# Combining stage of a one-core encoder layer: half the frames' loads moved into the stage before, frame products issued ahead

## The chip, the cores and the metric

The kernel runs on one core of a Trainium2 chip, in one launch. A core has a matrix engine (TensorE, "PE" in the trace; "PEld" is its load of the stationary operand), three engines for elementwise work (VectorE "DVE", ScalarE "ACT", GpSimd "POOL"), a fifth engine (SyncE, "SP") that here only issues transfers, and 16 DMA engines that carry all transfers. The metric is device time of one execution in microseconds (us); lower is better. Times are medians of several executions.

## The reference

One layer of a streaming encoder over 2048 prompt frames and 32 frames of a running stream, 1024 numbers each, all in float32. Mixers (a recurrence, attention, an output projection) give `x`; what matters here is the end of the layer:

```python
x = layer_norm(ALPHA * x + m, lp['ln1_g'], lp['ln1_b'])
x = layer_norm(ALPHA * x + grouped_moe(x, router_w, router_b, lp['e_w1'], lp['e_w3'], lp['e_w2']),
               lp['ln2_g'], lp['ln2_b'])
```

`grouped_moe` sends each frame to 2 of 32 experts and adds their two results, each times a gate. So the last step is, for every frame with normed row h and its experts' rows y0 and y1: `layer_norm(ALPHA * h + gate0 * y0 + gate1 * y1)`.

## The kernel before

The kernel is a row of stages, each a block in which all five engines run a program of their own; engines meet at a stage's end. Within a stage they wait for each other by semaphores that count up. The last three stages are `mix` (it writes h to device memory as `scratch_h` and works out the routing), `experts` and `combine`.

**`experts`** goes through 48 blocks of 128 gathered rows. In each, TensorE forms two products with the weights w1 and w3 ("h1", "h3"; tile `e_H`) and one with w2 (`e_Y`); a block is made of two halves that may belong to different experts, so each weight has a "first" place and a "second" one. SyncE loads the weights one block ahead. A load whose expert is already there is skipped by a condition (`cond=fresh`), but its semaphore still counts. The second place of w1 is the tile `rows_in`, that of w3 is `shared1`; the two first places of w1 are the first 16 slices of the tile `fy`. The tile `shared0` is not used in this stage. SyncE issues the loads of block 1 and the first w2 of block 0 ahead of its loop (`first_row(1, 1, "w1", "w3")`, `first_row(0, 0, "w2")`), and the rest as the products free the places. The results are stored to `scratch_ypad`.

**`combine`** goes through 17 tiles of 128 frames (the last has 32). `t` is the tile, `s = t % 4` its place:

- SyncE loads the tile's frames h (128x1024, 0.52 MB) into `z_h[s]`, four tiles ahead: the load of tile t+4 waits for the sum of tile t (`load`), and behind it in SyncE's queue stands the store of tile t (`store`). Between the first loads stand those of the norm's gain and offset (0.52 MB each).
- GpSimd gathers the experts' rows by two indirect transfers of 0.52 MB for a tile into `z_y[s]`, four tiles ahead (`gather`). Its queue for a tile is: gather of tile t+4 (after the sum of tile t), then, after VectorE's multiplication by the gain, the addition of the offset to half of the columns.
- TensorE adds up in PSUM (`Z[s]`), half of the columns at a time: the frame product (stationary `scaled` = ALPHA times the identity, moving h; L3170) and two experts' products (stationary `diag` = gate times the identity, moving y; L3175). A float32 product of 128x512 is two records in the trace, so a tile has 4 records of L3170 and 8 of L3175. The first frame product of a tile waits for its frames, and from tile 4 on for ScalarE's read of the same place of PSUM four tiles back ("norm"); the experts' products wait for the gates and the gathered rows.
- VectorE takes mean and variance from PSUM (L3230, L3232, L3233), ScalarE the root, VectorE its inverse and the shift (L3237, L3238), ScalarE writes the normed row to `z_z` (L3196), and VectorE (one tile behind: `finish`, L3223 and L3224) and GpSimd (L3157) apply gain and offset. ScalarE also makes the `diag` tiles (L3188), two tiles ahead.

The order of each engine's work is that of the Python code; nothing is scheduled. The functions that the change touches, and what calls them, with the profile's line numbers:

Of the kernel before, what the change touches and what calls it, by code (L numbers as in the profile page):

```python
# [12 lines left out]
P = 128  # L13
D = 1024
# [5 lines left out]
TILES = NT + 1  # L20
# [16 lines left out]
BLOCKS = HALF_BLOCKS // 2  # L37
# [2781 lines left out]
def experts(nc, io, keep):  # L2819

    with ExitStack() as ctx:  # L2821
# [20 lines left out]
        a = sb("e_a", [P, DE])  # L2842
# [13 lines left out]
        pe = Steps(sem("e_pe_steps"), ["h1", "h3"])  # L2856
# [23 lines left out]
        @block.sync  # L2880
        def _(sp):
            first_row, second_row = expert_loads(sp, io, keep)

            def body(b, s, last=False):
                if not last:
                    sp.wait_ge(*pe.after("h1", b))
                    second_row(b + 1, "w1")
                    sp.wait_ge(*pe.after("h3", b))
                    second_row(b + 1, "w3")
                sp.wait_ge(*ype.after("y1", b - 1))  # L2890
                second_row(b, "w2")
                if not last:
                    first_row(b + 1, 1 - s, "w2")

            def ahead(b, s):
                sp.wait_ge(*pe.after("h3", b - 2))
                hold(sp, sp_held)
                first_row(b, s, "w1", "w3")

            first_row(1, 1, "w1", "w3")  # L2900
            first_row(0, 0, "w2")
            with sp.Fori(0, PAIRED - 1) as j:
                for s in (0, 1):
                    body(2 * j + s, s)
                    ahead(2 * j + s + 2, s)
            body(BLOCKS - 2, 0)
            body(BLOCKS - 1, 1, last=True)

        @block.gpsimd
# [161 lines left out]
def combine(nc, io, keep):  # L3071

    with ExitStack() as ctx:  # L3073
        def sb(name, shape, dt=F32):
            return ctx.enter_context(nc.sbuf_tensor(name, shape, dt))

        def sem(name):
            return ctx.enter_context(nc.semaphore(name))


        SLOTS = 4
        Z = [ctx.enter_context(nc.psum_tensor(f"z_Z{s}", [P, D], F32)) for s in range(SLOTS)]
        gain, offset = sb("z_gain", [P, D]), sb("z_offset", [P, D])
        h = sb("z_h", [P, SLOTS, D])
        y = sb("z_y", [P, SLOTS, 2, D])
        scaled = sb("z_scaled", [P, P])
        diag = sb("z_diag", [P, SLOTS, 2, P])
# [1 line left out]
        stats, mv, std = sb("z_stats", [P, SLOTS, 2, 6]), sb("z_mv", [P, SLOTS, 5]), sb("z_std", [P, SLOTS])  # L3089
        weights_loaded = sem("z_weights_loaded")  # L3090
        scaled_made = sem("z_scaled_made")
        h_loaded = [sem(f"z_h_loaded{s}") for s in range(SLOTS)]
        y_loaded = [sem(f"z_y_loaded{s}") for s in range(SLOTS)]
        stored = [sem(f"z_stored{s}") for s in range(SLOTS)]
        pe = Steps(sem("z_pe_steps"), ["sum"])
# [6 lines left out]
        HALF = D // 2  # L3102
# [4 lines left out]
        @block.sync  # L3107
        def _(sp):
            def load(t):
                s, _ = turn(t)  # L3110
                if t >= SLOTS:
                    sp.wait_ge(*pe.after("sum", t - SLOTS))
                sp.dma_start(h[:, s, :], io["h"][t * P:(t + 1) * P, :]).then_inc(h_loaded[s], 16)

            def store(t):
                s, _ = turn(t)
                sp.wait_ge(*pool.after("out", t))
                sp.wait_ge(*done.after("out", t))
                dst = io["y_sample"][0] if t == NT else io["y_prompt"][0, t * P:(t + 1) * P, :]
                sp.dma_start(dst, z[0:NEW if t == NT else P, s, :]).then_inc(stored[s], 16)  # L3120

            load(0)
            load(1)
            sp.dma_start(gain[:, :], io["ln2_g"].broadcast_to([P, D])).then_inc(weights_loaded, 16)
            sp.dma_start(offset[:, :], io["ln2_b"].broadcast_to([P, D])).then_inc(weights_loaded, 16)
            load(2)
            load(3)
            for t in range(TILES):
                if t + SLOTS < TILES:
                    load(t + SLOTS)  # L3130
                store(t)
            for s in range(SLOTS):
                sp.wait_ge(stored[s], 16 * len(range(s, TILES, SLOTS)))
# [25 lines left out]
        @block.tensor  # L3159
        def _(eng):  # L3160
            pe.begin(eng)
            eng.wait_ge(scaled_made, 1)
            for t in range(TILES):
                s, n = turn(t)
                eng.wait_ge(h_loaded[s], 16 * (n + 1))
                if t >= SLOTS:
                    eng.wait_ge(*act.after("norm", t - SLOTS))
                for half in (0, 1):
                    at = slice(half * HALF, (half + 1) * HALF)
                    eng.matmul(Z[s][:, at], scaled[:, :], h[:, s, at], start=True, stop=False)  # L3170
                    if half == 0:
                        eng.wait_ge(*diags.after("diag", t))
                        eng.wait_ge(y_loaded[s], 32 * (n + 1))
                    for i in (0, 1):
                        mm = eng.matmul(Z[s][:, at], diag[:, s, i, :], y[:, s, i, at], start=False, stop=(i == 1))  # L3175
                mm.then_inc(*pe.done("sum"))

        @block.scalar
        def _(eng):
# [63 lines left out]
def build(nc, io):  # L3243

    with ExitStack() as ctx:
# [9 lines left out]
        with ExitStack() as inner:  # L3255
# [8 lines left out]
            for name, shape in (("c_q", [P, PAIRS, NEW]), ("c_knew", [P, PAIRS, NEW]), ("c_negc", [HEADS, NEW]),  # L3264
# [16 lines left out]
                                      for n in ("w1", "w3", "w2")}  # L3281
            keep["e_second_loaded"] = {n: inner.enter_context(nc.semaphore(f"e_{n}_second_loaded"))
                                       for n in ("w1", "w3", "w2")}
            mix(nc, io, keep)
            experts(nc, io, keep)
        combine(nc, io, keep)


# [37 lines left out]
```

## Time and profile before

| | us |
|---|---|
| median of 3 executions | 3716.58 |
| lowest, highest | 3716.42, 3720.50 |
| the profiled execution | 3715.63 |
| its span in the trace | 3713.8 |
| `experts`, about | 2478 to 3596 |
| `combine`, about | 3600 to 3714 |

The profiled execution took 1.8 us more than its span, and 0.95 us less than the median. Times in the trace count from the span's start. An engine's row gives its start, its length, the line of the kernel, the operation and the tiles (`out<-in`), and in brackets how long the engine had been idle and what ended the wait. TensorE's granted clock is given as a share of full speed: 1.00 is 2.4 GHz, 0.50 is 1.2 GHz.

### The profile page before, as it was taken

How to read it: one execution, taken by the hardware profiler on the slowest of the kernel's cores; microseconds unless marked ns; L12 is line 12 of the kernel's file. 1: busy time of each engine (PE TensorE's matmuls, PEld its weight loads, DVE VectorE, ACT ScalarE, POOL GpSimd, SP SyncE). 2: the span in 40 equal slices, each digit the busy share in tenths (PEclk: the TensorE clock that was granted, in tenths of full speed). 3: DMA queues.
4: the chain of work that ended last, by engine and by line, in shares of the span. 5: the costliest groups of instructions: out<-in, count | busy, mean ns of one | idle time of the engine just before them, and what ended most of it. 6: DMA issues, size and time to landing. Idle time of an engine off the chain costs nothing. (4 is left out here: it accounts for less than half of the span.)

```text
span 3713.8 us, 76830 instructions
## 1 busy us (share of the span) xinstructions
PE 3556.3 (96%) x30173; PEld 2169.6 (58%) x30174; DVE 1616.7 (44%) x3567; ACT 964.4 (26%) x1798; POOL 230.0 (6%) x350
## 2 busy tenths in 40 slices
PE   9999979999999999979999999969999999999988
PEld 5555558988989888855555655543333333333333
DVE  1222226676767676767777435541111111111118
ACT  3333323333333333335555311110000000000003
POOL 0000010000000000011110000000000000000005
PEclk9999989999999999989999999979999999999999
DMA  6222230000000000022011522246657576643437
GB/s 230 77 80 88 79 86 8 11 19 11 19 11 19 11 19 11 15 87 61 15 47 55 205 82 102 81 160 258 247 233 291 202 291 264 251 186 136 166 118 303
DMA packets 146576, 430.56 MB, mean 116 GB/s; under 512 B 30713, under 2 KB 78977, under 8 KB 134017
## 3 DMA queue, kind: packets, MB, share of 16 engines
q1 hardware_dynamic: 127776, 359.27, 26.2%
q0 software_dynamic: 11616, 42.21, 3.2%
q10 hardware_dynamic: 6912, 25.17, 1.8%
q8 instruction: 206, 3.38, 0.4%
q14 instruction: 66, 0.53, 0.1%
HBM read 750.99 MB, written 78.27 MB: 223 GB/s over the span
## 5 line engine op out<-in xcount | busy, mean ns | idle before, releaser
L794 PE MATMUL rp_pa<-r_xT,w_rwkv 128*128 128x128 f32 x3808 | 479.5, 280 | 10.7 <-DMA r_xT<-scratch_xT 10.7
L307 PE MATMUL fp<-f_w,f_xT 128*128 128x411 f32 (+1 forms) x1360 | 483.8, 511 | 3.2 <-issue 3.2
L794 PEld LDWEIGHTS rp_pa<-r_xT,w_rwkv 128*128 128x128 f32 x3808 | 445.6, 192 | 37.9 <-issue 26.8
L307 PEld LDWEIGHTS fp<-f_w,f_xT 128*128 128x128 f32 x1360 | 253.7, 190 | 200.7 <-issue 200.7
L2951 PE MATMUL e_H<-rows_in,e_xT 128*64 128x512 f32 x768 | 345.0, 603 | 18.1 <-DMA rows_in<-in_moe_w 16.5
L2952 PE MATMUL e_H<-fy,e_xT 128*64 x768 | 344.9, 603 | 0.0
L2970 PE MATMUL e_Y<-e_w,e_gT 128*64 128x512 f32 x768 | 339.8, 595 | 1.0 <-DMA e_w<-in_moe_w 1.0
L2951 PE MATMUL e_H<-shared,e_xT 128*64 128x512 f32 x768 | 339.8, 595 | 0.0
L2952 PE MATMUL e_H<-e_w,e_xT 128*64 x768 | 339.8, 595 | 0.0
L2971 PE MATMUL e_Y<-e_w,e_gT 128*64 x768 | 339.8, 595 | 0.0
L2951 PEld LDWEIGHTS e_H<-rows_in,e_xT 128*64 128x64 f32 x768 | 106.5, 139 | 235.9 <-issue 212.8
L2951 PEld LDWEIGHTS e_H<-shared,e_xT 128*64 128x64 f32 x768 | 101.3, 137 | 197.0 <-issue 191.4
L2970 PEld LDWEIGHTS e_Y<-e_w,e_gT 128*64 128x64 f32 x768 | 101.3, 137 | 196.7 <-issue 189.6
L3048 DVE COPY e_gT<-e_GT 128x512 f32<-128x512 f32 x48 | 33.2, 691 | 343.3 <-PE e_GT L2959 343.3
L1838 ACT ACTIVATE a_z<-a_z,a_low 128x1024 f32<-128x1024 f32 (+4 forms) x192 | 171.1, 895 | 7.5 <-DVE a_inv L1895 4.2
L3060 DVE TENSOR_TENSOR e_g<-e_a,e_H 128x512 f32<-128x512 f32 x48 | 33.0, 687 | 312.4 <-PE e_H L2952 312.4
L3053 DVE COPY e_y<-e_Y 128x512 f32<-128x512 f32 x48 | 33.2, 691 | 307.2 <-PE e_Y L2971 307.2
L1396 DVE COPY_PREDICATED r_XT<-r_mask,rp_cb 128x512 f32<-128x512 int32 (+1 forms) x85 | 57.2, 673 | 232.2 <-PE rp_cb L920 224.9
L3021 ACT ACTIVATE e_a<-e_H 128x512 f32<-128x512 f32 x48 | 28.7, 597 | 483.0 <-PE e_H L2952 483.0
L1777 PE MATMUL a_turned<-ident,a_z 128*128 128x128 f32 x1088 | 150.6, 280 | 1.8 <-ACT a_pT L1821 1.8
L1791 PE MATMUL a_oT<-a_pT,a_v 128*64 128x256 f32 (+1 forms) x1152 | 149.6, 381 | 2.6 <-issue 2.6
L1777 PEld LDWEIGHTS a_turned<-ident,a_z 128*128 128x128 f32 x1088 | 118.4, 141 | 40.8 <-issue 24.0
(441 smaller groups left out, 5566.4 us busy)
## 6 DMA issues: line engine op xcount, KB each, us to landing
e_w<-in_moe_w SPq DMA_DIRECT2D x144, 2048.0 KB
fy<-in_moe_w SPq DMA_DIRECT2D x48, 2048.0 KB
rows_in<-in_moe_w SPq DMA_DIRECT2D x48, 2048.0 KB
shared<-in_moe_w SPq DMA_DIRECT2D x48, 2048.0 KB
scratch_ypad<-e_y ACTq DMA_DIRECT2D x48, 512.0 KB, 2.7
scratch_xT<-f_xT SPq DMA_DIRECT2D x17, 512.0 KB, 5.5
r_xT<-scratch_xT SPq DMA_DIRECT2D x17, 512.0 KB, 3.7
scratch_h<-m_h SPq DMA_DIRECT2D x17, 512.0 KB, 2.6
```

What stands on the lines that cost most here:

```text
L307: mm = eng.matmul(A[n][:, 0:width], xT[:, t % 2, k, :], w[:, k, CUTS[n]:CUTS[n + 1]], start=(k == 0), stop=(k == KD - 1))
L794: mm = eng.matmul(pre_bank(bank)[:, f * P:(f + 1) * P], w[:, d, (i + f) * P:(i + f + 1) * P], xT[:, slot, d, :], start=(d == 0), stop=(d = ...
L1396: eng.copy_predicated(XT[:, :, :, lo:C], each(mask[:, 1, n - 1, lo:C], lo), eight(CB)[:, :, :, lo:C])\
L1777: mm = eng.transpose(turned[n % 3][:, (2 * e + tt) * P:(2 * e + tt + 1) * P], cols(b, tt, e, i * P, P), ident)
L1791: mm = eng.matmul(oT[rows, first:2 * P], v[:, i, rows], pT[:, r, e * 2 * P + first:(e + 1) * 2 * P], start=(i == 0), stop=(i == 2 * b + 1))
L1838: eng.activation(cols(b, tt, e, a, m), cols(b, tt, e, a, m), ACT.Exp, bias=lowest, scale=-1.0, accum_out=total[:, s, h, 2 * tt + e:2 * tt ...
L2951: eng.matmul(out[lower, :], xT[:, s, k, lower], second_of[w][:, k, :], start=on, stop=off)
L2952: mm = eng.matmul(out[upper, :], xT[:, s, k, upper], first_of[w][:, bass.ds(place, 1), k, :], start=on, stop=off)
L2970: eng.matmul(Y[half][lower, :], gT[:, k, lower], second_of["w2"][:, k, at], start=on, stop=off)
L2971: mm = eng.matmul(Y[half][upper, :], gT[:, k, upper], first_of["w2"][:, bass.ds(place, 1), k, at], start=on, stop=off)
L3048: eng.tensor_copy(gT[:, :, :], GT[:, :].rearrange("p (k t) -> p k t", k=KE)).then_inc(*ydve.done("gT"))
L3053: eng.tensor_copy(y[:, s, 512:D], Y[1][:, :]).then_inc(*ydve.done("y1"))
```

## The change

The frames get eight places in place of four: four slices of `shared0` (tiles 0 to 3, 8 to 11, 16) and four pairs of slices of `fy` (tiles 4 to 7, 12 to 15). The frames of tiles 0 to 3 are loaded at the beginning of `experts`, ahead of SyncE's loop, and those of tiles 4 to 7 in its last block, once product h1 of block 47 has read w1 out of `fy`. In `combine` the loads of tiles 8 to 16 are left, each after the sum of eight tiles back. TensorE's products are put in another order: the frame products of tiles 0 to 3 first, and from tile 4 on each tile's frame products stand two tiles ahead of its experts' products. The first frame product waits until both loads that count on its semaphore (tiles t and t+4) have landed.

```diff
@@ experts, SyncE @@
             first_row(1, 1, "w1", "w3")
             first_row(0, 0, "w2")
+            def frames(*tiles):
+                for t in tiles:
+                    sp.dma_start(keep["z_h"][t], io["h"][t * P:(t + 1) * P, :]).then_inc(keep["z_h_loaded"][t % 4], 16)
+
+            frames(0, 1, 2, 3)
             with sp.Fori(0, PAIRED - 1) as j:
...
             body(BLOCKS - 2, 0)
+            sp.wait_ge(*pe.after("h1", BLOCKS - 1))
+            frames(4, 5, 6, 7)
             body(BLOCKS - 1, 1, last=True)
@@ combine @@
-        h = sb("z_h", [P, SLOTS, D])
+        h = keep["z_h"]
...
-        h_loaded = [sem(f"z_h_loaded{s}") for s in range(SLOTS)]
+        h_loaded = keep["z_h_loaded"]
@@ combine, SyncE @@
             def load(t):
                 s, _ = turn(t)
-                if t >= SLOTS:
-                    sp.wait_ge(*pe.after("sum", t - SLOTS))
-                sp.dma_start(h[:, s, :], io["h"][t * P:(t + 1) * P, :]).then_inc(h_loaded[s], 16)
+                sp.wait_ge(*pe.after("sum", t - 2 * SLOTS))
+                sp.dma_start(h[t % (2 * SLOTS)], io["h"][t * P:(t + 1) * P, :]).then_inc(h_loaded[s], 16)
...
-            load(0)
-            load(1)
             sp.dma_start(gain[:, :], io["ln2_g"].broadcast_to([P, D])).then_inc(weights_loaded, 16)
             sp.dma_start(offset[:, :], io["ln2_b"].broadcast_to([P, D])).then_inc(weights_loaded, 16)
-            load(2)
-            load(3)
             for t in range(TILES):
-                if t + SLOTS < TILES:
-                    load(t + SLOTS)
+                if t + 2 * SLOTS < TILES:
+                    load(t + 2 * SLOTS)
                 store(t)
@@ combine, TensorE @@
-            for t in range(TILES):
+
+            def frame(t):
                 s, n = turn(t)
-                eng.wait_ge(h_loaded[s], 16 * (n + 1))
+                eng.wait_ge(h_loaded[s], 16 * max(n + 1, 2))
                 if t >= SLOTS:
                     eng.wait_ge(*act.after("norm", t - SLOTS))
                 for half in (0, 1):
                     at = slice(half * HALF, (half + 1) * HALF)
-                    eng.matmul(Z[s][:, at], scaled[:, :], h[:, s, at], start=True, stop=False)
-                    if half == 0:
-                        eng.wait_ge(*diags.after("diag", t))
-                        eng.wait_ge(y_loaded[s], 32 * (n + 1))
+                    eng.matmul(Z[s][:, at], scaled[:, :], h[t % (2 * SLOTS)][:, at], start=True, stop=False)
+
+            def experts_rows(t):
+                s, n = turn(t)
+                eng.wait_ge(*diags.after("diag", t))
+                eng.wait_ge(y_loaded[s], 32 * (n + 1))
+                for half in (0, 1):
+                    at = slice(half * HALF, (half + 1) * HALF)
                     for i in (0, 1):
                         mm = eng.matmul(Z[s][:, at], diag[:, s, i, :], y[:, s, i, at], start=False, stop=(i == 1))
                 mm.then_inc(*pe.done("sum"))
+
+            for t in range(SLOTS):
+                frame(t)
+            for t in range(TILES):
+                experts_rows(t)
+                if SLOTS <= t + 2 < TILES:
+                    frame(t + 2)
@@ build @@
+            keep["z_h"] = [keep["shared"][0][:, t, :] for t in range(4)]
+            keep["z_h"] += [keep["fy"][:, 2 * t:2 * t + 2, :].rearrange("p a b -> p (a b)") for t in range(4)]
+            keep["z_h_loaded"] = [inner.enter_context(nc.semaphore(f"z_h_loaded{p}")) for p in range(4)]
             mix(nc, io, keep)
             experts(nc, io, keep)
-        combine(nc, io, keep)
+            combine(nc, io, keep)
```

TensorE at the start of `combine`, before: frame products (`z_h,z_scaled`) and experts' products (`z_y,z_diag`) by halves, here tiles 0 and 1; `Z0` is the place in PSUM.

```order
L3170 MATMUL z_Z0<-z_h,z_scaled 128x512
L3175 MATMUL z_Z0<-z_y,z_diag 128x512 x2
L3170 MATMUL z_Z0<-z_h,z_scaled 128x512
L3175 MATMUL z_Z0<-z_y,z_diag 128x512 x2
L3170 MATMUL z_Z1<-z_h,z_scaled 128x512
L3175 MATMUL z_Z1<-z_y,z_diag 128x512 x2
```

The same place of the changed kernel, whose frames are read from `shared0` and `fy`:

```order
L3175 MATMUL z_Z0<-shared0,z_scaled 128x512 x2
L3175 MATMUL z_Z1<-shared0,z_scaled 128x512 x2
L3175 MATMUL z_Z2<-shared0,z_scaled 128x512 x2
L3175 MATMUL z_Z3<-shared0,z_scaled 128x512 x2
L3184 MATMUL z_Z0<-z_y,z_diag 128x512 x4
L3184 MATMUL z_Z1<-z_y,z_diag 128x512 x4
L3184 MATMUL z_Z2<-z_y,z_diag 128x512 x4
L3175 MATMUL z_Z0<-fy,z_scaled 128x512 x2
L3184 MATMUL z_Z3<-z_y,z_diag 128x512 x4
L3175 MATMUL z_Z1<-fy,z_scaled 128x512 x2
```

All eight frame products of tiles 0 to 3 moved ahead of the first experts' product; from tile 4 on the frame products of t+2 stand behind the experts' products of t.

SyncE at the start of `experts`, before: the first w2 of block 0, then the loop, whose first load is the second w1 of block 1.

```order
L2292 DMA e_w2<-in_moe_w2 128x4096
L2902 UNCONDITIONAL_BRANCH
L2902 ISA
L2297 ISA [waits e_pe_steps]
L2297 TENSOR_LOAD block_info
L2297 ISA x2
```

And the same place of the changed kernel:

```order
L2292 DMA e_w2<-in_moe_w2 128x4096
L2906 DMA shared0<-scratch_h 128x1024 x4
L2909 UNCONDITIONAL_BRANCH
L2909 ISA
L2297 ISA [waits e_pe_steps]
L2297 TENSOR_LOAD block_info
```

Four loads of frames moved in front of the wait for h1 of block 0; nothing else of that queue moved.

## Rows read from the trace of the kernel before

**Rows 1.** Chain that ended last, within `combine`: start, length (us), what.

```profile
3601.93 10.26 DMA z_y<-scratch_ypad,row
...
3612.32 3.75 PE z_Z L3175 x4
...
3617.32 1.72 PE z_Z L3175 x4
3619.03 0.86 PE z_Z L3170 x2
...
3701.64 1.31 DVE z_stats L3230 x2
```

**Rows 2.** Groups by line and shape, 3600 to 3714: count, busy, mean ns, idle before.

```profile
L3175 PE MATMUL z_Z<-z_y,z_diag 128*128 128x512 f32 x136 | 65.9, 607 | 6.9 <-DMA z_y<-scratch_ypad,row 6.9
L3170 PE MATMUL z_Z<-z_h,z_scaled 128*128 128x512 f32 x68 | 36.2, 614 | 7.5 <-DMA z_h<-scratch_h 7.5
```

**Rows 3.** Stretches of `combine`: each engine's busy us (instructions), PEclk, DMA share, GB/s.

```profile
3599.60:3600.30 0.70, 0.00 (x0) 0.00 (x0) 0.23 (x1) 0.34 (x2) 0.00 (x0) 0.54 0.00 0
3612.30:3616.70 4.40, 4.38 (x5) 1.84 (x6) 0.00 (x0) 0.00 (x0) 0.00 (x0) 0.50 1.03 419
3640.00:3690.00 50.00, 50.00 (x118) 22.00 (x117) 44.78 (x80) 19.16 (x40) 36.14 (x30) 1.00 1.02 407
```

**Rows 4.** Timeline at the start of `combine`: start, length, engine, line, operation.

```profile
3599.79 0.82 SPq L3113 DMA_DIRECT2D z_h<-scratch_h  x2
...
3600.03 0.23 DVE L3213 TENSOR_SCALAR z_scaled<-ident 128x128 f32<-128x128 f32 x1 [3.47 <-PEq L2821]
...
3600.66 0.42 SPq L3124 DMA_DIRECT2D z_gain<-in_ln_g  x1
```

**Rows 5.** Tile z_h, issue to landing: the second load (issued 3600.2).

```profile
DMA to landing us min/median/max: 4.6/4.6/4.6
```

**Rows 6.** Tile z_y, issue to landing: gathers of 3600.6, 3601.9, 3604.5, 3681.9 (slowest later).

```profile
DMA to landing us min/median/max: 8.6/8.6/8.6
...
DMA to landing us min/median/max: 10.3/10.3/10.3
...
DMA to landing us min/median/max: 12.5/12.5/12.5
...
DMA to landing us min/median/max: 9.7/9.7/9.7
```

**Rows 7.** Timeline of one tile's cycle in `combine`, VectorE, ScalarE and GpSimd.

```profile
3624.22 1.30 DVE L3230 BATCH_NORM_STATS2 z_stats<-z_Z 128x6 f32<-128x512 f32 x2 [2.72 <-PE z_Z L3175]
...
3625.86 1.22 DVE L3223 TENSOR_TENSOR z_z<-z_z,z_gain 128x1024 f32<-128x1024 f32 x1
...
3627.17 1.76 POOL L3157 TENSOR_TENSOR z_z<-z_z,z_offset 128x512 f32<-128x512 f32 x1 [4.99 <-DVE z_z L3223]
...
3627.91 1.03 DVE L3238 SCALAR_TENSOR_TENSOR z_mv<-z_mv 128x1 f32<-128x1 f32 x1
...
3628.98 1.20 ACT L3196 ACTIVATE z_z<-z_Z,z_mv 128x1024 f32<-128x1024 f32 x1 [2.80 <-DVE z_mv L3238]
...
3629.37 1.30 DVE L3230 BATCH_NORM_STATS2 z_stats<-z_Z 128x6 f32<-128x512 f32 x2 [0.43 <-PE z_Z L3175]
...
3630.40 0.99 POOL L3145 DMA_INDIRECT z_y<-scratch_ypad,row  x1 [0.30 <-issue]
```

**Rows 8.** Start of `experts`, timeline: SyncE's second w1 of block 1; TensorE's h1 of block 1.

```profile
2492.97 0.08 SPq L2299 DMA_DIRECT2D rows_in<-in_moe_w  x1
...
2500.07 0.61 PE L2951 MATMUL e_H<-rows_in,e_xT 128*64 128x512 f32 x1 [0.83 <-ACT e_xT L3008]
```

**Rows 9.** Stretches at the start and in the last block of `experts`, columns as in rows 3.

```profile
2484.00:2494.00 10.00, 10.00 (x42) 4.87 (x40) 0.00 (x0) 0.60 (x1) 0.00 (x0) 0.85 1.01 420
2495.00:2499.60 4.60, 4.24 (x24) 2.14 (x20) 1.01 (x2) 0.58 (x1) 0.11 (x1) 1.00 0.01 3
...
3574.00:3578.00 4.00, 4.00 (x22) 1.33 (x20) 0.00 (x0) 0.00 (x0) 0.00 (x0) 1.00 0.01 4
```

## The prediction, made before the changed kernel was run

> **What bounds the kernel now.** The change touches the last stage and the loads ahead of it, so I read the last 114 us. The chain of waits first: from 3612.32 it is TensorE without a break until the statistics of tile 16 at 3701.64, experts' products and frame products in turn [rows 1]. Ahead of that it is one transfer: the second gather of tile 0, issued at 3601.93 and landed at 3612.19. Behind TensorE comes a tail of VectorE and GpSimd that begins with those statistics; its last product ended at 3701.62, 0.02 us ahead of them. The table of stretches shows the three things that lie close together while the tiles run: TensorE busy all the time, VectorE 44.8 us of 50, and the DMA engines' busy share at 1.02 with 407 GB/s [rows 3]. So TensorE is the bound of the tiles, but not by much. The groups by line give TensorE's work: 136 and 68 records, 12 for each of 17 tiles, and its only two waits, 7.5 us for the first frames and 6.9 us for the first gathered rows [rows 2]. At full clock four records take 1.72 us and two take 0.86 us, 0.43 us each, so a tile costs 5.15 us, its frame part 1.72 and its experts' part 3.43 [rows 1]. The first five records ran at half clock (3612.3 to 3616.7, clock 0.50 [rows 3]); 0.86 us apart, they cost about 2.1 us more than at full clock.
>
> What idles is plain: between 3600.3 and 3612.3 TensorE ran two records, and waited for transfers.
>
> **The change part by part.**
>
> *TensorE's start.* The first frame products now need only the scaled identity (ready at 3600.26 [rows 4]) and frames that landed during `experts`. They start at 3600.3. Sixteen records (four tiles) run there. The clock is down at that time (0.54 in 3599.6 to 3600.3 [rows 3]), as in the kernel before when its long run began, so I charge the same ramp: 4.4 us at half clock (5 records), then 11 records at 0.43, 4.7 us. Frame products end at 3609.4.
>
> *The first gather.* Does it land by then? Before, it shared the DMA engines with two loads of frames, gain and offset and two more loads of frames. In the changed kernel gain and offset are issued first, where the first two loads of frames stood (from 3599.79 [rows 4]), and nothing of SyncE's queue follows. The second of those landed 4.6 us after its issue at 3600.2, at 3604.8 [rows 5]; from then on the gathers have the engines to themselves. At about 400 GB/s a gather of 0.52 MB takes 1.3 us. Bounds for the second gather: no earlier than the second frames' 4.6 us would give, 3606.5, and no later than before, 3612.2 (10.3 us [rows 6]). I take 3607.5, near the lower end, since the two loads that the lower row timed were equally large and ran beside one another, while the upper row shared with four more. That is 1.9 us ahead of the 3609.4 at which TensorE is ready. So the gather leaves the path, and no idle time is left in which the clock could fall.
>
> *The tiles.* Nothing is removed from TensorE's work: 204 records before and after. Before, 202 of them took 3612.32 to 3701.62, 89.30 us, ramp included [rows 1]. Now 204 run without a break from 3600.3: 89.30 + 2 x 0.43 = 90.2 us, so the last sum is there at 3690.5. The last tile's experts' products are 3.43 us, so the sum of tile 15 comes at 3687.1.
>
> *VectorE becomes late at both ends.* One tile costs VectorE the time from its statistics at 3624.22 to the end of the shift at 3628.94, 4.72 us, and then it idles 0.43 us for TensorE [rows 7]. The shift itself (L3238) ends just when GpSimd's addition (3627.17 + 1.76) ends; that wait belongs to the cycle. Where sums now come 3.43 us apart (tiles 0 to 2, and 16 after 15), VectorE can't follow. At the front this is made good: sum 0 is at 3609.4 + 3.43 = 3612.9, and 16 cycles of 4.77 us (with the small gap between instructions) from there end at 3689.2, behind which TensorE's own pace is the later one. At the end it isn't: statistics of tile 16 start at 3687.1 + 4.77 = 3691.8, not at 3690.5. Before they started at 3701.64 [rows 1]. The tail behind is unchanged. **Sum: 3691.8 - 3701.6 = -9.8 us.**
>
> *New waits on TensorE.* The frame products of t+4 now stand behind the experts' products of t+2 and wait for ScalarE's read of tile t. In the cycle of rows 7 the sum is read from 3624.2 and ScalarE's read ends at 3630.2, 6.0 us later; the frame products come 2 x 5.15 = 10.3 us after the sum. Cover: 4.3 us. Queued behind a wait there would be everything of TensorE. At the front (sums 0, 1, 2 at 3612.9, 3616.4, 3619.8) VectorE's lag moves the reads to about 3616.4, 3622.4 and 3627.1, against frame products of tiles 4, 5, 6 at 3619.8, 3624.9 and 3630.1: still covered, by 2.5 us at the least. Cost 0; if the read were that much later, its excess.
>
> *Gathers.* GpSimd issues the second gather of tile t+4 6.2 us after sum t (3630.40 against 3624.2 [rows 7]); it is needed at the experts' products of t+4, 3 x 5.15 + 1.72 = 17.2 us after that sum: 11.0 us for landing, where it had 3 x 5.15 + 0.86 - 6.2 = 10.1 before. The slowest after the front took 9.7 us [rows 6]. The tightest is tile 5: sum 1 comes early but the issue follows VectorE's cycle, and 9.3 us are left. There nothing else of weight is in flight, since frames for tiles up to 7 are there. Cost 0 (upper end 0.4 us, from the 9.7).
>
> *Loads of frames in `combine`.* Nine are left; the load of t+8 stands in SyncE's queue where that of t+4 stood, with the same semaphore, in front of the same store. Eight of 0.52 MB leave the stage. While TensorE is the bound this is worth nothing.
>
> *Loads in the last block.* Four loads (2.1 MB, 5 us at 420 GB/s) are issued after h1 of block 47, about 3574. The DMA engines carry 4 GB/s there [rows 9]; only the store of block 46 and SyncE's wait for block 46 (some 14 us later) follow. Cost 0.
>
> *Loads at the start of `experts`.* This is the place where the change can cost. SyncE issues the four at about 2483.3 to 2485, into DMA engines that are full: 420 GB/s in 2484 to 2494, and at rest in 2495 to 2499.6, with 3 GB/s [rows 9]. The weights were queued ahead of them, so they run behind these, from about 2494.5 to 2499.5 (2.1 MB at 420 GB/s). Next to them in SyncE's queue is the second w1 of block 1, at 2492.97, a skipped load (0.08 us, and nothing moved after 2495). Its semaphore must have counted when h1 of block 1 begins at 2500.07 [rows 8]. Bounds: 0, if its count comes at once or by 2500.1; and if it comes behind the frames, up to 2 us after their last byte (4.6 us for the second of two loads, less 2 x 1.3 of data [rows 5]), 2501.5, 1.4 us late. I take 0, nearer to the row: 2499.5 is before 2500.07.
>
> The page DMA: Bandwidth & Descriptors of the Trainium skill, in its section on queues, rings and completion order, says that a semaphore's increment is a strongly ordered write that lands only after every earlier write of that DMA engine, across its queues. By that rule the skipped load's count would follow the frames' data, and the sum would be -8.4 to -9.8; it is the second rival below.
>
> The same page's specifications give an HBM limit of about 358 GB/s for one core. By that the stage's 2.1 MB per tile would take 5.9 us while frames are still loaded. The trace has 407 GB/s over 50 us, and the measurement decides.
>
> **The rivals.**
>
> *The gather isn't earlier.* If its 10.3 us are its own (address reading, four gathers issued close together) and not the frames' share, TensorE ends its frame products at 3609.4, waits 2.8 us, and runs 188 records from 3612.2: 80.7 us and 0.2 for stray gaps, last sum 3693.1, statistics 16 at 3694.4: -7.2 us. For it: the fourth gather took 12.5 us [rows 6]. Against it: it queues behind three others, the second behind one.
>
> *The frames delay block 1.* If the skipped load's count waits for the frames' data, as worked out above, up to 1.4 us: -8.4. It shows as idle time of TensorE before h1 of block 1.
>
> *TensorE's clock comes up earlier or stays up.* If the clock is full from 3600.3 the 2.1 us of the ramp go too, frame products end at 3607.2, the gather just makes it, and the sum is -11.9, or -11.6 with a 0.3 us wait. Against it: 0.54 in the 0.7 us ahead.
>
> *Slower: gathers bind the tiles.* The loop is sum t, second gather of t+4 (6.2 us), its landing L, experts' products (3.43): four tiles in 9.6 + L. It binds from L = 11.0 us. To lose the 9.8 us over the 13 tiles from 4 on, a tile must take 5.9 us, which is L = 14.0; at L = 15 the kernel is 3.2 us slower, 3719.8. For it: the DMA engines are saturated, and the first gathers took 8.6 to 12.5 [rows 3, 6]. Against it: after the front none was over 9.7 [rows 6], and bytes per tile don't rise.
>
> **How the numbers follow.** Forecast: profiled execution 3715.63 - 9.8 = 3705.8; the median lies 0.95 us above that execution, so 3706.8. Chances: forecast 0.60 (its own spread about 1.5 us each way); block 1 delayed 0.14 (3708.2); gather not earlier 0.14 (3709.4); clock early 0.08 (3704.9); slower 0.04 (3719.8). What a measurement can tell from no change is 0.2%, 7.4 us, so the limit is 3709.1. The third case stands on it and goes half to each side; from the forecast's and the second case's spread I take 0.07 more to "same". Faster 0.80, same 0.16, slower 0.04. The range reaches from the clock's case less 1.5 us, 3703.4, to the late gather with some tenths of waits and the spread of the medians, 3711.5.
>
> **What would show it.** Right: TensorE busy from 3600.3 to 3690.5 with 16 frame records first and no wait for gathered rows; clock at 0.50 for the first 4 to 5 us and never after; second gather of tile 0 landed in under 6.5 us; VectorE without idle time in the first four tiles and before the last; block 1 of `experts` starting within 0.1 us of before. Wrong: idle time before the first experts' product (late gather), before h1 of block 1 (frames in the way), before frame products of tiles 4 to 6 (reads late), or a VectorE cycle over 5.15 us, which would make it the bound of all tiles.

## The result, and the profile after

| | before | changed |
|---|---|---|
| first comparison, median (6 executions each) | 3716.50 | 3702.01 |
| lowest, highest | 3714.74, 3720.50 | 3698.85, 3702.70 |
| profiled execution | 3715.63 | 3702.70 |
| its span | 3713.8 | 3700.9 |
| last stage: scaled identity's start to the end of the span | 113.77 | 104.20 |
| `experts`: first transposed x to the scaled identity | 1121.4 | 1118.4 |

The ratio is 0.9963, 95% interval 0.9953 to 0.9973: 14.5 us by the medians, where 9.8 were forecast, and 3702.0 lies 1.4 us under the range's lower end. The last stage accounts for 9.6 us of the 12.9 between the two profiled executions. The other 3.3 lie ahead of it: 0.4 before `experts` begins and 2.9 in it, in a stage whose products the change does not touch. The median moved by 1.6 us more than the profiled executions did: before it lay 0.9 above the profiled one, changed it lies 0.7 below. So there are two questions: whether the 9.6 us come from what the prediction named, and what the rest is.

The chain of waits of the changed kernel answers to [rows 1]. No transfer stands in the last stage's part of it any more. Columns: start, length, what.

```profile
3596.70 0.24 DVE z_scaled L3230
...
3596.98 9.85 PE z_Z L3175 x16
3606.83 10.30 PE z_Z L3184 x24
3617.13 1.72 PE z_Z L3175 x4
3618.85 3.43 PE z_Z L3184 x8
...
3680.65 3.45 PE z_Z L3184 x8
...
3684.12 1.31 DVE z_stats L3247 x2
...
3687.82 1.02 DVE z_mv L3255
3688.84 1.22 DVE z_stats L3247 x2
...
3691.70 1.77 POOL z_z L3161
```

The sixteen frame records stand first, three tiles of experts' products follow without a gap, then the two kinds alternate. At the end the order of the chain turns: the last tile's sum is ready, but its statistics wait for VectorE to finish tile 15. The stretches (each engine's busy us, TensorE's granted clock, DMA share, GB/s) answer to [rows 3]:

```profile
3596.98:3602.40 5.42, 5.42 (x7) 2.33 (x8) 0.00 (x0) 2.79 (x7) 3.96 (x4) 0.50 0.84 268
3603.00:3609.00 6.00, 6.00 (x15) 2.65 (x14) 0.00 (x0) 0.00 (x0) 3.43 (x4) 1.00 1.00 387
3640.00:3680.00 40.00, 40.00 (x94) 17.67 (x93) 35.56 (x62) 15.33 (x31) 27.95 (x22) 1.00 0.93 367
```

The half clock lasts 5.4 us from the first product and never comes back while products run. TensorE is busy in all of the 40 us; the DMA engines carry 367 GB/s where they carried 407, since the last eight tiles have no frames to load.

The first two gathers of the changed kernel, issue to landing (issued 3597.30 and 3598.59), answer to [rows 6]:

```profile
DMA to landing us min/median/max: 6.5/6.5/6.5
...
DMA to landing us min/median/max: 6.9/6.9/6.9
```

The second lands at 3605.5, 1.3 us before TensorE is ready for it at 3606.83. Before it took 10.3 us.

VectorE in the front of the stage, timeline (start, length, operation), answers to [rows 7]:

```profile
3618.38 1.28 DVE L3247 BATCH_NORM_STATS2 z_stats<-z_Z 128x6 f32<-128x512 f32 x2
...
3622.06 1.03 DVE L3255 SCALAR_TENSOR_TENSOR z_mv<-z_mv 128x1 f32<-128x1 f32 x1
3623.02 1.28 DVE L3247 BATCH_NORM_STATS2 z_stats<-z_Z 128x6 f32<-128x512 f32 x2
...
3632.62 1.30 DVE L3247 BATCH_NORM_STATS2 z_stats<-z_Z 128x6 f32<-128x512 f32 x2 [0.25 <-PE z_Z L3184]
```

Without a wait between two tiles its cycle is 4.64 us (tiles 2 to 3), and it has caught up with TensorE by tile 5, the first after tile 1 whose statistics wait for a sum again. Tile 1 did wait, 1.0 us, which the prediction's sign (no idle time in the first four tiles) had not allowed for.

The start of `experts`: SyncE's four loads of frames, the skipped load behind them, and TensorE's h1 of block 1, timeline rows; they answer to [rows 8].

```profile
2482.96 1.99 SPq L2906 DMA_DIRECT2D shared<-scratch_h  x4
2492.49 0.09 SPq L2299 DMA_DIRECT2D rows_in<-in_moe_w  x1
...
2499.58 0.61 PE L2960 MATMUL e_H<-rows_in,e_xT 128*64 128x512 f32 x1 [0.83 <-ACT e_xT L3017]
```

And the DMA engines there, answering to [rows 9], with the four loads' time from issue to landing:

```profile
2498.00:2499.00 1.00, 0.75 (x7) 0.56 (x5) 0.67 (x2) 0.59 (x1) 0.00 (x0) 1.00 1.00 410
2499.00:2500.00 1.00, 0.42 (x2) 0.34 (x4) 0.48 (x1) 0.00 (x0) 0.18 (x1) 1.00 0.27 107
...
DMA to landing us min/median/max: 13.9/15.1/16.2
```

Block 1 begins at 2499.58 with the same 0.83 us for ScalarE's copy as before, while the last of the frames' data still arrives: the fourth load, issued at 2484.5, landed 16.2 us later, at 2500.7. Block 1 stands 21.31 us behind the stage's first product; before it was 21.41.

### The profile page after: what moved, and what is told of

It reads as the page before. It is cut to its first block and busy times, and to the rows that moved or that the text cites. A ratio compares the mean times of both kernels' runs of the same rounds, so it can differ in the third digit from the quotient of the medians.

```text
span 3700.9 us, 76830 instructions
## 1 busy us (share of the span) xinstructions
PE 3555.2 (96%) x30173; PEld 2171.1 (59%) x30174; DVE 1617.1 (44%) x3567; ACT 964.3 (26%) x1798; POOL 230.0 (6%) x350
## 5 line engine op out<-in xcount | busy, mean ns | idle before, releaser
L794 PE MATMUL rp_pa<-r_xT,w_rwkv 128*128 128x128 f32 x3808 | 479.4, 280 | 10.9 <-DMA r_xT<-scratch_xT 10.9
L2960 PE MATMUL e_H<-rows_in,e_xT 128*64 128x512 f32 x768 | 345.3, 603 | 15.0 <-DMA rows_in<-in_moe_w 13.3
```

What stands on the lines that cost most here:

```text
L794: mm = eng.matmul(pre_bank(bank)[:, f * P:(f + 1) * P], w[:, d, (i + f) * P:(i + f + 1) * P], xT[:, slot, d, :], start=(d == 0), stop=(d = ...
L2960: eng.matmul(out[lower, :], xT[:, s, k, lower], second_of[w][:, k, :], start=on, stop=off)
```

## The experiments

In each profile I measured two lengths: from TensorE's first product of `experts` to the start of the scaled identity, and from there to the end of the span. The second resolves tenths of a microsecond; the medians don't, because whole executions scatter (below). Each length is that of one profiled execution. The ratio is not the quotient of the two medians: for the changed kernel's three comparisons it stands for 13.8, 9.3 and 10.8 us, where the medians differ by 14.5, 10.9 and 12.4.

| kernel | `experts` | waits for w1 in it | last stage | ratio to before, interval |
|---|---|---|---|---|
| before | 1121.4 | 16.5 | 113.8 | |
| changed | 1118.4 | 13.3 | 104.2 | 0.9963 (0.9953 to 0.9973) |
| 1 order only | 1118.3 | 12.7 | 122.0 | 1.0035 (1.0021 to 1.0048) |
| 2 loads only | 1121.5 | 14.0 | 110.0 | 0.9988 (0.9979 to 0.9997) |
| 3 placement only | 1118.6 | 14.7 | 113.5 | 1.0008 (0.9999 to 1.0017) |
| 4 loads unused | 1120.7 | 13.1 | 113.6 | 1.0011 (1.0002 to 1.0020) |
| 5 changed again | 1121.7 | 14.3 | 104.3 | 0.9975 (0.9963 to 0.9986) |
| 6 one tile ahead | 1125.0 | 17.5 | 102.9 | 0.9968 (0.9958 to 0.9977) |
| 7 loads put back | 1124.3 | 17.6 | 109.0 | 0.9987 (0.9977 to 0.9997) |
| 8 clock kept up | 1128.0 | 19.1 | 103.1 | 0.9967 (0.9955 to 0.9979) |
| 9 three edits more | 1121.8 | 17.1 | 101.6 | 0.9970 (0.9958 to 0.9981) |
| 10 changed, third time | 1121.5 | 13.6 | 103.2 | 0.9971 (0.9960 to 0.9983) |
| 11 loads late | 1121.6 | 14.5 | 104.4 | 0.9967 (0.9954 to 0.9979) |

**1. The order alone.** TensorE's new order in the kernel before: frames loaded in the last stage, four places.

```diff
 (kernel before)
-            for t in range(TILES):
...
-                    eng.matmul(Z[s][:, at], scaled[:, :], h[:, s, at], start=True, stop=False)
...
+            for t in range(SLOTS):
+                frame(t)
+            for t in range(TILES):
+                experts_rows(t)
+                if SLOTS <= t + 2 < TILES:
+                    frame(t + 2)
```

> Kernel before with TensorE's new order alone (frame products of tiles 0 to 3 first, then two tiles ahead); frames are loaded in the last stage as before, four places. Stage theory: all that the change gives lies in the last stage, and the order alone can't use it, since the frames of tiles 2 and 3 land only some 14 and 16.5 us after the stage begins and now stand ahead of every experts' product; -1 to +2 us against before. Rival (something ahead of the last stage got shorter by 3 to 5 us through the change): the same here, as this kernel has none of the early loads.

Measured: 1.0035, 13 us slower (8 to 18), last stage 8.2 us longer. Expected was something between -1 and +2, and the size is a miss. The profiled execution, 3716.39, is the fastest of this kernel's five; the others took 3722.2 to 3729.8, so the stage's 8.2 us need not be all that the order costs. TensorE's waits in the last stage, by what ended them (total us, times, longest):

```profile
PE z_Z L3171 <- DMA z_h<-scratch_h: 19.3, 10, 7.6
```

Two of the ten are those at the front. The others are in the tiles, rows of the timeline with the idle time before them:

```profile
3604.86 5.49 PE L3171 MATMUL z_Z<-z_h,z_scaled 128*128 128x512 f32 x8 [3.65 <-DMA z_h<-scratch_h]
3626.93 1.99 PE L3171 MATMUL z_Z<-z_h,z_scaled 128*128 128x512 f32 x4 [1.13 <-DMA z_h<-scratch_h]
3633.10 1.99 PE L3171 MATMUL z_Z<-z_h,z_scaled 128*128 128x512 f32 x4 [0.75 <-DMA z_h<-scratch_h]
```

I had looked at the front only. With four places the frames of t+4 are requested after sum t, and behind the store of t-1 in SyncE's queue. They are needed behind the experts' products of t+2, where before it was those of t+3: one tile earlier, and in eight tiles they come too late, by 8.0 us in all. So the eight places are what lets the order work, not only what takes the first loads away.

**2. The loads alone.** The changed kernel with TensorE's order of before.

```diff
 (changed kernel)
-            for t in range(SLOTS):
-                frame(t)
-            for t in range(TILES):
-                experts_rows(t)
-                if SLOTS <= t + 2 < TILES:
-                    frame(t + 2)
+            for t in range(TILES):
...
+                    eng.matmul(Z[s][:, at], scaled[:, :], h[t % (2 * SLOTS)][:, at], start=True, stop=False)
...
```

> Changed kernel with TensorE's order of before (frame and experts' products by halves, tile by tile); eight places and early loads stay. Stage theory: the first gather lands 6.9 us after its issue in place of 10.3, so the experts' products start 3.4 us earlier, and nothing else: -3.4 us against before, -3 to -4. Rival (early loads or placement shorten the experts' stage): -6.5 to -8.5, with waits for w1 in that stage 3 to 5 us shorter than those of before on the same chip.

Measured: 0.9988, 4.5 us less than before (1 to 8), last stage 110.0, 3.8 less. The first experts' product starts 8.7 us behind the scaled identity, where it was 12.3:

```profile
3608.70 3.75 PE L3179 MATMUL z_Z<-z_y,z_diag 128*128 128x512 f32 x4 [6.36 <-DMA z_y<-scratch_ypad,row]
```

It still waits 6.4 us for the gather, and nothing fills that time. The order then adds 5.8 us (110.0 to 104.2). The 6.4 us of that wait are gone, less the 1.3 us by which VectorE is late at the end; the remaining 0.7 is not placed.

**3. The placement alone.** The kernel before with the last stage's tiles where the changed kernel has them.

```diff
 (kernel before)
-        h = sb("z_h", [P, SLOTS, D])
+        h = [keep["fy"][:, 8 + 2 * p:10 + 2 * p, :].rearrange("p a b -> p (a b)") for p in range(SLOTS)]
...
-        combine(nc, io, keep)
+            combine(nc, io, keep)
```

> Kernel before with the last stage's tiles placed as in the changed kernel (above those of the earlier stages, frames' four places in slices 8 to 15 of fy); same loads, same order. Stage theory: 0 us, within 1. Rival in its form 'placement': -3 to -5 us, all ahead of the last stage.

Measured: 1.0008 (interval 0.9999 to 1.0017), last stage 113.5. Placement gives nothing; by the interval it may cost up to 6 us, which the profile's last stage doesn't show.

**4. The early loads, unused.** As kernel 3, with the eight loads in `experts`; the last stage loads its frames again.

```diff
 (kernel 3)
+            frames(0, 1, 2, 3)
             with sp.Fori(0, PAIRED - 1) as j:
...
+            sp.wait_ge(*pe.after("h1", BLOCKS - 1))
+            frames(4, 5, 6, 7)
             body(BLOCKS - 1, 1, last=True)
+            for p in range(4):
+                sp.wait_ge(keep["x_h_loaded"][p], 32)
```

> As the kernel with placement alone, and in addition the changed kernel's eight loads of frames in the experts' stage, whose data nobody uses; the last stage loads its frames again as before. Stage theory: 0 us, within 1. Rival in its form 'early loads': -3 to -5 us, all in the experts' stage, seen as shorter waits for w1 of blocks 12, 14, 25 and 33.

Measured: 1.0011 (1.0002 to 1.0020), last stage 113.6, `experts` 1120.7. The ratio puts it some 4 us above the kernel before, which its profile can't show, being the fastest of its eleven executions. Beside kernel 3, timed with it, the loads neither give nor cost anything: the means of eleven executions each are 3716.8 and 3716.7. The rival in both forms falls.

**5 and 10. The changed kernel again.** The same kernel beside the kernel before, twice.

> The changed kernel once more, timed beside the kernel before. Theory: the change gives 9.6 us in the last stage (from the scaled identity to the end of the span 113.8 us before, 104.2 after) and nothing ahead of it; the 14.5 us of the first comparison hold some 5 us of chance, since the waits for w1 in the experts' stage lay between 12.7 and 16.5 us in six profiles of five kernels. So: median 8 to 11 us under that of before, last stage 104.2 within 0.3. Rival (the change also shortens what stands ahead): 13 to 16 us under before again.

> The changed kernel a third time, beside the kernel before and beside the kernel with three edits more. Theory as before: last stage 104.2 us, median 8 to 11 us under before; what the first comparison showed beyond that was chance. Rival: 13 to 16 us.

Measured: 3704.75 against 3715.65 (0.9975) and 3703.46 against 3715.89 (0.9971): 10.9 and 12.4 us. By the medians neither reaches 13, though both intervals do (5 to 14 and 6 to 15 us); the second lies above the 8 to 11 that I expected. The last stage took 104.3 and 103.2. The clock's ramp accounts for the 1.1 us between them: the sixteen frame records took 10.01 and 8.70 us.

**6. One tile ahead.**

```diff
 (changed kernel)
-                if SLOTS <= t + 2 < TILES:
-                    frame(t + 2)
+                if SLOTS <= t + 1 < TILES:
+                    frame(t + 1)
```

> Changed kernel with a tile's frame products one tile ahead in place of two. If the end is set by VectorE's cycle of 4.65 us behind a sum that comes 3.43 us after the one before, the last sum now comes 5.15 us after it and TensorE sets the end: last stage 1.2 us shorter than 104.2, 103.0. Rival (two tiles ahead are needed as cover for ScalarE's read): waits of TensorE in front of frame products, stage longer.

Measured: last stage 102.9. The number is the expected one, but not for the expected reason: 1.1 of the 1.3 us is the ramp (8.71 us for the frame records, where 104.2 had 9.85). TensorE does set the end now (the statistics of tile 16 wait 0.43 us for it), but two waits are new:

```profile
3634.44 3.67 PE L3184 MATMUL z_Z<-z_y,z_diag 128*128 128x512 f32 x8 [0.40 <-DMA z_y<-scratch_ypad,row]
3637.95 1.88 PE L3175 MATMUL z_Z<-fy,z_scaled 128*128 128x512 f32 x4
3639.98 3.67 PE L3184 MATMUL z_Z<-z_y,z_diag 128*128 128x512 f32 x8
```

Against kernel 10, whose ramp was the same (103.2), it gains 0.3 us: 1.2 expected at the end, less some 0.9 for the two. The experts' products start 0.56 us late at 3634.44 and 0.3 us late at 3639.98 (four frame records from 3637.95 are 1.72 us); the gather issued at 3630.6 landed there 9.2 us later, at 3639.8. It has no waits of frame products; two tiles ahead were not needed as cover for ScalarE's read. They do leave the gathers of tiles 4 to 6 one tile's frame products, 1.72 us, more time.

**7. The four loads put back,** beside gain and offset, their data unused.

```diff
 (changed kernel)
+            unused(0)
+            unused(1)
             sp.dma_start(gain[:, :], ...
             sp.dma_start(offset[:, :], ...
+            unused(2)
+            unused(3)
```

> Changed kernel with the four loads of frames at the last stage's start put back beside gain and offset, their data unused. If the frames' share of the DMA engines made the first gathers late, the second gather lands 10.3 us after its issue again in place of 6.9, TensorE waits 2 us before the first experts' product and some 1.5 us more before the second, and the stage takes 107 to 108 us. Rival (the gather's time is its own): 6.9 us again, stage 104.2.

Measured: the second gather lands 10.9 us after its issue, and the last stage takes 109.0. Landing of that gather, and the product that waits for it:

```profile
DMA to landing us min/median/max: 10.9/10.9/10.9
...
3617.36 12.23 PE L3194 MATMUL z_Z<-z_y,z_diag 128*128 128x512 f32 x24 [3.99 <-DMA z_y<-scratch_ypad,row]
```

So it was the frames' share of the DMA engines that made the first gathers late: the prediction's first rival is refuted. The stage is longer than I expected by 1 us, since the wait had a second price. The 24 records took 12.23 us, by the same row of the changed kernel 10.46. Stretches of that kernel:

```profile
3616.50:3617.40 0.90, 0.04 (x1) 0.07 (x1) 0.00 (x0) 0.00 (x0) 0.00 (x0) 1.00 1.04 428
3617.40:3622.00 4.60, 4.60 (x7) 1.96 (x8) 0.00 (x0) 0.00 (x0) 0.00 (x0) 0.63 1.02 417
```

After 4.0 us without products the clock fell just as they began again.

**8. The clock kept up.**

```diff
 (changed kernel, experts, TensorE, behind the last product)
+            for n in range(14):
+                eng.matmul(XT[0][:, 0:P], ident, ident, start=True, stop=True)
```

> Changed kernel with 14 products of 128x128 (result unused) behind the experts' last product, in time that TensorE idles, so that its clock is still up when the frame products begin. If the half clock costs its 2.8 us there (16 records took 9.85 us, 6.9 at full clock), the frame products end 2.9 us earlier; the second gather, 8.8 us after the scaled identity, then ends last and the stage gains 1.3 us: 102.9. Rival (the clock falls in the stage change whatever was run before): 104.2.

Measured: last stage 103.1, expected 102.9. The sixteen frame records take 7.13 us, and now the gather is last:

```profile
3613.50 10.54 PE L3186 MATMUL z_Z<-z_y,z_diag 128*128 128x512 f32 x24 [1.37 <-DMA z_y<-scratch_ypad,row]
```

The filler did not delay the stage change: from the last expert's product to the scaled identity 4.76 us, 4.75 without it.

**9. Three edits more:** kernels 6 and 8 together, and gain and offset loaded in the experts' last block.

```diff
 (changed kernel with the edits of 6 and 8)
+            sp.dma_start(keep["z_gain"], ...)
+            sp.dma_start(keep["z_offset"], ...)
             frames(4, 5, 6, 7)
             body(BLOCKS - 1, 1, last=True)
```

> Changed kernel with three edits more: frame products one tile ahead (1.2 us in its own run), the 14 filler products that keep TensorE's clock up, and the loads of gain and offset moved into the experts' last block, so that the first gathers share the DMA engines with nothing. If the ramp is gone and the second gather lands 5.6 us after its issue (as the gathers did that met no other traffic), frame products and gather end together 7.5 us after the scaled identity, against 10.1 in the changed kernel: last stage 100.4 us, 3.8 less than 104.2, 13.4 less than before; median 12 to 15 us under that of before. Rival (filler delays the stage change): the experts' stage ends later than its waits for w1 explain.

Measured: last stage 101.6, 1.2 more than expected. The second gather lands 5.3 us after its issue and no longer delays anything, but the loop of gathers binds twice:

```profile
3633.38 3.67 PE L3186 MATMUL z_Z<-z_y,z_diag 128*128 128x512 f32 x8 [0.52 <-DMA z_y<-scratch_ypad,row]
...
3639.01 3.67 PE L3186 MATMUL z_Z<-z_y,z_diag 128*128 128x512 f32 x8 [0.24 <-DMA z_y<-scratch_ypad,row]
```

Its profile is 1.5 to 2.7 us better in the last stage than those of the changed kernel; its median, 3703.47, is that of the changed kernel beside it, 3703.46. A gain of that size is below what these medians tell apart.

**11. All eight loads in the last block,** none at the beginning of `experts`.

```diff
 (changed kernel)
-            frames(0, 1, 2, 3)
...
-            frames(4, 5, 6, 7)
+            frames(0, 1, 2, 3, 4, 5, 6, 7)
```

> Changed kernel with the frames of tiles 0 to 3 loaded in the experts' last block too, just ahead of those of 4 to 7, and none at the experts' beginning. If the four loads at the beginning cost nothing (the skipped load behind them counted in time), h1 of block 1 starts 21.3 us after the first product of the stage as in both kernels, and the last stage takes 104.2 us. Rival (they cost up to 1.4 us): block 1 starts earlier than in the changed kernel by that much.

Measured: block 1 begins 21.38 us behind the first product, and the last stage takes 104.4. The four loads at the beginning cost nothing, and the place is free to choose.

## Why the prediction was right, and where it was wrong

*TensorE's start, right in mechanism, off in size.* It starts 0.28 us after the scaled identity begins, as forecast, at half clock. The ramp was 4.4 us by the forecast and lasted 5.4 in this profile; the frame products took 9.85 us where 9.1 were forecast. In three profiles of the changed kernel they took 9.85, 10.01 and 8.70, so the ramp differs from one execution to the next, and the forecast lies inside.

*The first gather, right that it leaves the path, too early in size.* Forecast to land 7.5 us after the scaled identity, bounds 6.5 and 12.2; it landed after 8.8. From its issue it took 6.9 us where 5.6 were forecast, over the 6.5 us named as the sign of being right. In kernel 9, with no other loads, it took 5.3. The forecast had the gather's neighbours right and their share too small: gain and offset alone cost it 1.6 us. The cover of 1.9 us was 1.3, and some of that was luck: the ramp had made TensorE later too. In kernel 10, with the short ramp, the gather landed less than 0.2 us ahead of its product.

*The tiles, right.* 204 records without a break: the sum of tile 15 came 87.4 us after the scaled identity, forecast 87.1.

*VectorE at the end, right.* It did become late behind tile 15: the statistics of tile 16 come one cycle of 4.65 us after those of tile 15 (3688.77 and 3684.12 in the timeline), forecast 4.77. In kernel 6 they wait for TensorE again.

*No new waits in front of frame products, right.* There is none in any profile of the changed kernel. *No waits for gathers in the tiles, right,* but close: kernels 6 and 9 show how little is spare (0.2 to 0.6 us of waits in two tiles each). The prediction took 9.7 us for the slowest gather after the front, from [rows 6]; one issued at 3676.7 took 9.9, so its upper end should have been 0.6 us and not 0.4.

*The loads at the start of `experts`, right.* Cost 0 as chosen, shown by the changed kernel's own rows and by kernel 11. DMA: Bandwidth & Descriptors of the Trainium skill, section on queues, rings and completion order, has a semaphore's increment land only after every earlier write of that DMA engine. The skipped load's count did not follow the frames' data: h1 of block 1 waits for that count and began at 2499.58, and the fourth load of frames, ahead of the skipped one in SyncE's queue, landed only at 2500.7. The trace records the count at 2492.56, 0.07 us after the skipped load's own issue, and not at a transfer's end. So the rule, which speaks of what a DMA engine writes, did not bear on this count, and the 1.4 us that I had drawn from it as a bound did not show. My own reason for the 0, that the frames' data would end ahead of that product, did not hold and was not needed.

*The sum for the last stage.* -9.8 forecast, -9.6 in the first profile, -9.4 and -10.6 in the others. Its two halves are measured: 3.8 us from the loads (kernel 2), 5.8 us from the order on top (changed against kernel 2). What I had not seen is that the order without the loads loses 8.2 us (kernel 1).

*From the profile to the median, wrong.* This is the step that failed, and with it the range: "the median lies 0.95 us above that execution, so 3706.8", with a lower end of "the clock's case less 1.5 us, 3703.4". I carried over one profile's distance to one median of three as if it were fixed, gave the scatter of executions 1.5 us, and put what stands ahead of the last stage at no difference between two executions. Of the 4.8 us between 3706.8 and 3702.0, that last term makes 3.3 and the distance from profile to median 1.6 (0.95 above forecast, 0.69 below measured); the last stage makes 0.2 the other way. Executions of the kernel before, 75 of them over the four comparisons, lie between 3705.4 and 3722.9 with a standard deviation of 3.4 us; 21 of the changed kernel between 3698.9 and 3711.1, deviation 3.1. A difference of two medians of six such numbers has itself a deviation of over 2 us. By the medians the three comparisons gave 14.5, 10.9 and 12.4 us. All executions together give means of 3715.4 and 3704.1: 11.3 us less, with an uncertainty of about 1.6 (twice the root of 3.1 squared over 21 plus 3.4 squared over 75). That takes all executions as draws from one distribution; they ran on different chips, so the uncertainty may be larger. The first comparison was the largest of the three.

The scatter goes with TensorE's granted clock, averaged over an execution. Of the kernel before, 69 executions have it on record one by one: 13 at 0.976 or 0.977 took 3719.4 us in the mean, 34 at 0.978 took 3715.8, 19 at 0.979 took 3712.6 and 3 at 0.980 took 3708.5. No run shows which causes which.

One place where time differs can be seen. TensorE's waits in `experts` for w1, of the kernel before and of the changed one (total us, times, longest):

```profile
PE e_H L2951 <- DMA rows_in<-in_moe_w: 16.5, 4, 5.7
```

```profile
PE e_H L2960 <- DMA rows_in<-in_moe_w: 13.3, 4, 4.8
```

They are the same four blocks in both, and 3.2 us apart; over thirteen profiles they lie between 12.7 and 19.1, with the changed kernel at 13.3, 14.3 and 13.6. The waits are not all of it: `experts` without them took 1103.9 to 1108.9 us, and its first product comes between 2474.3 and 2480.1. The length of `experts` lies between 1118.3 and 1128.0, 1118.3 to 1121.4 in three profiles without any early loads and 1118.4 to 1128.0 in ten with them. That the longest are among those with loads would speak for a cost, not a gain, and kernel 4 beside kernel 3 shows neither. So the 2.9 us by which the first pair of profiles differ in `experts` lie inside what its length varies by without the change's doing.

The split of chances also holds a slip: by the amounts that the prediction names, faster comes to 0.82 and same to 0.14, where it has 0.80 and 0.16.

What stays open: the pooled 11.3 us and the last stage's 9.4 to 10.6 us agree within their uncertainty, but 1 us more could be real. And why the granted clock and the waits for w1 differ from one execution to the next was not found.

## What to carry to other kernels

Where an engine waits at a stage's start for two kinds of data, look at what shares the DMA engines with the later one: moving loads out gave 3.8 us only because a gather landed earlier, and the work that can run without the gather gave 5.8 more. Work pulled ahead needs its inputs ahead by as much: the same order with four places lost 8.2 us in the last stage. And before a range is stated in tenths of a percent, the scatter of single executions has to be known; three executions of one kernel don't show it, and the length of the stage in the profile is the better witness of a small change.

## What the runs showed of the hardware

The clock's ramp at the same place of the program varied: sixteen 128x512 records that began at half clock took 9.85, 10.01, 10.04, 8.70, 8.71 and 8.66 us, and 7.13 where 28 small records had run until 1.1 us before. After 4.0 us of idle time the clock fell as the products began (kernel 7); after 1.4 us it stayed up (kernel 8, 24 records in 10.54 us). These are single cases.

The second gather of the stage, 0.52 MB in 4 KB rows, landed 5.3 us after its issue with no loads beside it (kernel 9), 6.9 beside two loads of 0.52 MB, and 10.3 to 10.9 beside six. GpSimd issues one every 1.29 us, which is 406 GB/s; the changed kernel's first eight landed 6.5 to 6.9 us after their issue, so the DMA engines kept up with that. The page DMA: Bandwidth & Descriptors of the Trainium skill has in its specifications an HBM limit of about 358 GB/s per core, which is a stack's 716 GB/s shared by two cores. Here one core ran, and the trace has 407 GB/s over 50 us before [rows 3]; the measurement decides.

A load that its condition skips counts on its semaphore at once: the one issued at 2492.49 counted at 2492.56, while the four loads ahead of it in the same queue landed between 2496.9 and 2500.7.

VectorE's shift (L3255), a 128x1 operation, takes 0.16 us when GpSimd is idle and 1.03 us while GpSimd adds the offset; it ends with that addition. By these rows GpSimd's 1.76 us are a part of VectorE's 4.64 us cycle; no run took the addition away to show it.
